# A third place for pair weights, a divided mixing step, denominators from the bank ring, and another order of a pair's products

**Trace summary.** How to read it: one execution, slowest core, us unless ns; L and a number is a source line. 1 busy time by engine, 2 the same in 40 slices (tenths; PEclk the granted TensorE clock), 3 DMA queues, 4 the chain that set the end, 5 groups by cost and what they waited for, 6 DMA issues and landing times.

```text
span 1654.3 us, 26394 instructions; the slowest of 8 cores (1635.1 to 1654.3 us)
## 1 busy us (share of the span) xinstructions
PE 1559.9 (94%) x9024; PEld 826.1 (50%) x9024; DVE 1020.1 (62%) x1825; ACT 492.7 (30%) x890; POOL 118.6 (7%) x227
## 2 busy tenths in 40 slices
PE   8999999899999778879999999799999999999997
PEld 4444566676774333336666564244444444444443
DVE  2875674465467465647666664775655665565488
ACT  2210122222221233237767784322112111211000
POOL 3100001000000000000000000011111111110000
PEclk9999999999999899889999999799999999999999
DMA  9997958998867724257666646145444545446822
GB/s 135 172 178 187 184 86 135 158 147 146 149 155 139 212 52 77 51 123 200 168 159 180 174 97 153 26 77 87 80 77 78 92 87 89 77 77 203 293 102 102
DMA packets 81794, 213.60 MB, mean 129 GB/s; under 512 B 9984, under 2 KB 41472, under 8 KB 74496
## 3 DMA queue, kind: packets, MB, share of 16 engines
q0 software_dynamic: 32112, 110.18, 41.5%
q1 hardware_dynamic: 43024, 95.43, 19.3%
q10 hardware_dynamic: 6528, 6.29, 1.2%
HBM read 286.92 MB, written 43.52 MB: 200 GB/s over the span
## 4 chain that ended last, share of the span: by engine, by line
PE 83%; DMA 7%; DVE 5%; issue 3%; ACT 1%; POOL 1%; DVEq 0%; ACTq 0%; POOLq 0%
PE ps L973 18%; PE ps L1005 10%; PE ps L701 9%; PE ps L782 8%; PE ps L830 7%; PE ps L785 7%; PE ps L1014 6%; PE ps L875 4%; PE ps L853 3%; PE ps L685 3%; PE ps L677 3%; DMA R_P<-wA 3%; DMA R_MG<-wBvg 2%; PE ps L743 1%; DMA R_Y<-xc 1%
## 5 line engine op out<-in xcount | busy, mean ns | idle before, releaser
L701 PE MATMUL ps<-R_XT,R_P 128*128 128x512 bf16 x704 | 203.1, 379 | 0.6 <-ACT R_Y L1060 0.6
L1195 ACT ACTIVATE R_P<-ps 128x512 bf16<-128x512 f32 (+2 forms) x320 | 171.6, 556 | 58.0 <-PE ps L853 48.9
L973 PE MATMUL ps<-R_XT,R_P 128*128 128x512 bf16 x768 | 169.8, 379 | 0.1
L1005 PE MATMUL ps<-R_Y,R_P 128*128 128x512 bf16 x736 | 162.6, 379 | 0.0
L973 PE MATMUL ps<-R_P 128*128 128x512 bf16 x576 | 130.8, 384 | 6.8 <-DVE R_P L1734 6.8
L1607 DVE TENSOR_TENSOR R_P<-R_P 128x512 bf16<-128x512 bf16 (+2 forms) x336 | 116.6, 375 | 31.4 <-ACT R_P L1195 27.3
L973 PEld LDWEIGHTS ps<-R_XT,R_P 128*128 128x128 bf16 x768 | 75.1, 98 | 90.9 <-issue 0.6
L875 PEld LDWEIGHTS ps<-R_MG,R_P 128*128 128x128 bf16 x1152 | 88.0, 98 | 60.1 <-issue 7.4
L875 PE MATMUL ps<-R_MG,R_P 128*128 128x129 bf16 x1152 | 114.5, 220 | 2.8 <-DVE R_P L1607 2.7
L1005 PEld LDWEIGHTS ps<-R_Y,R_P 128*128 128x128 bf16 x736 | 72.0, 98 | 86.9
L853 PE MATMUL ps<-R_P,R_MG 128*128 128x512 bf16 (+3 forms) x432 | 114.7, 308 | 0.3 <-ACT R_P L1195 0.3
(11 more groups left out here) (236 smaller groups left out, 2409.7 us busy)
## 6 DMA issues: line engine op xcount, KB each, us to landing
R_P<-wA POOLq DMA_DIRECT2D x92, 512.0 KB, 7.0
R_P<-wbr POOLq DMA_DIRECT2D x46, 256.0 KB, 4.6
R_MG<-v_scr SPq DMA_DIRECT2D x8, 1056.0 KB, 13.2
wo_scr<-wo POOLq DMA_DIRECT2D x16, 512.0 KB, 13.1
R_MG<-kT_scr SPq DMA_DIRECT2D x8, 1024.0 KB, 8.9
v_scr<-R_P SPq DMA_DIRECT2D x12, 528.0 KB, 12.3
R_Y<-wA POOLq DMA_DIRECT2D x12, 512.0 KB, 11.4
R_Y<-xc POOLq DMA_DIRECT2D x3, 2048.0 KB, 19.4
```

The lines of the kernel that those rows point to most:

```text
L701: i = h.matmul(PS[bank_of[name]][:, :], lhsT=ws[sl][:, kc, :], rhs=xT[:, kc, half * 512:(half + 1) * 512], start=kc == 0, stop=kc == 15)
L973: i = h.matmul(PS[bank][:, :], lhsT=gw[n % 2][:, w, kc, :], rhs=moving[:, kc, :], start=kc == 0 and m not in (3, 4, 5), stop=kc == 7, skip ...
L1005: o = h.matmul(PS[b][:, :], lhsT=wbr_at(n)[:, f, kc, :], rhs=Y[:, br * 8 + kc, half * 512:(half + 1) * 512], start=kc == 0, stop=kc == 7)
L1195: h.activation(out=pT[k % NP][:, 0:w], in_=PS[banks.of("s", hd, ui)][:, 0:w], func=AF.Exp, scale=SCALE_A).then_inc(act_exp.handle, act_exp ...
```

**Timings so far.**

| what | value |
|---|---|
| median of 3 runs | 1669.38 us (1657.39 to 1842.5) |
| profiled execution, its own time | 1655.88 us |
| span of its slowest core (core 0), mean granted clock | 1654.3 us, 0.975 |
| TensorE busy in the span | 1559.9 us (94%) |
| VectorE busy in the span | 1020.1 us (62%) |
| ScalarE busy in the span | 492.7 us (30%) |
| pair stage, 515 to 744 us: TensorE, VectorE busy; clock | 187.30, 131.20 of 229 us; 0.90 |
| memory attention, 985 to 1090 us: TensorE, VectorE busy; clock | 91.45, 65.63 of 105 us; 0.92 |
| gates and branches, 1090 to 1533 us: TensorE busy; clock | 443.00 of 443 us; 1.00 |

**Task.**

```python
proj = x @ w_in
q_a, k_a, v_a, z_a, u_g, v_g, z_g, q_c, z_c, g_logit = jnp.split(proj, split_at, axis=-1)
y_a = _moba_attention(q_a, k_a, v_a) * jax.nn.silu(z_a)
y_g = _spatial_gating(u_g, v_g, w_s, b_s, ln_v_g, ln_v_b) * jax.nn.silu(z_g)
mem_k, mem_v = mem @ w_mem_k, mem @ w_mem_v
y_c = _memory_attention(q_c, mem_k, mem_v) * jax.nn.silu(z_c)
gates = jax.nn.sigmoid(g_logit)
merged = (gates[:, :, 0] * (y_a @ w_branch_attn) + gates[:, :, 1] * (y_g @ w_branch_sgu)
          + gates[:, :, 2] * (y_c @ w_branch_mem))
x = _layer_norm(DN_ALPHA * x + merged @ w_out, ln_g, ln_b)
...
# in _spatial_gating: u = gelu(u); v = layer_norm(gelu(v))
mixed = jnp.einsum('gts,bcsgd->bctgd', w_causal, vc) + b_s.T[None, None, :, :, None]
return u * mixed.reshape(b, s, SGU_WIDTH)
```

**Patch.** Weights of pairs 2 to 12 go round three places instead of two, each in two parts, and a pair's load waits for the end of the pair three before it. The order of a pair's products goes from 1, 2, 0, 3, 4, 6, 5 to 2, 1, 3, 0, 4, 6, 5. The function that finished a mixing half is divided: the bias addition, and the two multiplications; for the first half the multiplications come after `pair_w`. In the memory attention the denominators are computed first and take their bank from a ring, projections are placed otherwise, ScalarE takes all copies of q_c chunks 6 and 7, and the two differences of x are stored in the pair stage and loaded again instead of being computed again.

```diff
-PAIR_ORDER = (1, 2, 0, 3, 4, 6, 5)
+PAIR_ORDER = (2, 1, 3, 0, 4, 6, 5)
...
+BESIDE = dict(zip([(hc, half, mt) for hc in range(2) for half in range(2) for mt in range(2)] + [(2, 0, 0), (2, 1, 0)],
+                  [(name, c, half) for name, c in LATE_CHUNKS[1:] for half in range(2)]))
...
+        mkn = lambda t, m: t.rearrange("p (m k n) -> p m k n", m=m, k=8)
+        pw_slots = [(mkn(P(0, 4096), 4), mkn(P(8, 3072), 3)), (mkn(P(40, 4096), 4), mkn(P(48, 3072), 3)), (mkn(P(60, 4096), 4), mkn(P(14, 3072), 3))]
+        pw = [(mkn(R_Y[:, 8192:12288], 4), mkn(R_Y[:, 12288:15360], 3)), (mkn(R_Y[:, 17408:21504], 4), mkn(R_Y[:, 21504:24576], 3))] + [
+            pw_slots[(n - 2) % 3] for n in range(2, len(PAIRS))]
...
             for n in range(len(PAIRS)):
-                if n < 4:
-                    e.wait_ge(pe_s, (29, 33, 35, 35)[n], 6)
-                    if n == 2:
+                if n < 5:
+                    e.wait_ge(pe_s, (29, 33, 35, 35, 35)[n], 6)
+                    if n == 3:
                         e.wait_ge(dve_s, 35, "22")
+                    if n == 4:
+                        for i in range(2):
+                            e.wait_ge(st_v[i], 5)
                 else:
-                    e.wait_ge(pe_p, n - 2, 5)
+                    e.wait_ge(pe_p, n - 3, 5)
                 for f, (name, c) in enumerate(PAIRS[n]):
                     s = l_pw(n, f)
-                    h.dma_start(out=pw[n][:, 2 * f:2 * f + 2, :, :].rearrange("p m k n -> p (m k) n"), in_=wA[rows_of[name] + c]).then_inc(s.handle, s.up("pair", n, by=16))
-
-            for i in range(2):
-                e.wait_ge(st_v[i], 5)
+                    h.dma_start(out=pw[n][0][:, 2 * f:2 * f + 2, :, :].rearrange("p m k n -> p (m k) n"), in_=wA[rows_of[name] + c]).then_inc(s.handle, s.up("pair", n, by=16))
+
+            e.wait_ge(pe_p, LASTP - 2, 5)
             stream(*FILL[0])
-            e.wait_ge(st_xs)
+            e.wait_ge(st_xs, "all")
...
+            e.wait_ge(dve_xp, 1)
+            h.dma_start(out=xs_s[:, 12288:16384], in_=x12p.rearrange("p k t -> p (k t)")).then_inc(st_xs.handle, st_xs.up("b", by=16))
+            h.dma_start(out=xs_s[:, 16384:20480], in_=x21p.rearrange("p k t -> p (k t)")).then_inc(st_xs.handle, st_xs.up("all", by=16))
...
+            e.wait_ge(pe_proj, "zc", 7, 1)
+            h.dma_start(out=x12, in_=xs_s[:, 12288:16384].rearrange("p (k t) -> p k t", k=8)).then_inc(l_xr[3].handle, l_xr[3].up("x12", by=16))
+            h.dma_start(out=x21, in_=xs_s[:, 16384:20480].rearrange("p (k t) -> p k t", k=8)).then_inc(l_xr[3].handle, l_xr[3].up("x21", by=16))
...
             def score_c(hc, half, mt):
                 for dc in range(2):
                     e.wait_ge(act_kv, "qc", 2 * hc + dc, 0)
-                    e.wait_ge(dve_kv, "qc", 2 * hc + dc, 1)
+                    e.wait_ge(act_kv if hc == 3 else dve_kv, "qc", 2 * hc + dc, 1)
                 e.wait_ge(act_mem, "mk", 7)
-                b = banks.take(e, SIDE if hc < 3 else (3,), ("sc", hc, half, mt), (act_mem, hc, half, mt))
+                b = banks.take(e, SIDE if hc < 3 else (2, 3), ("sc", hc, half, mt), (act_mem, hc, half, mt))
                 for dc in range(2):
                     i = h.matmul(PS[b][:, :], lhsT=mkT[:, 2 * hc + dc, mt * 128:(mt + 1) * 128], rhs=qc[hc][:, dc, half * 512:(half + 1) * 512], start=dc == 0, stop=dc == 1)
                 i.then_inc(pe_mem.handle, pe_mem.up("s", hc, half, mt))
 
-            def pv_c(hc, half, mt):
+            def pv_c(hc, half):
+
                 e.wait_ge(dve_mem, "mv", 7)
-                e.wait_ge(act_mem, hc, half, mt)
-                if mt == 0:
-                    for dc in range(2):
-                        banks.take(e, (dc,), ("oc", hc, half, dc), (dve_mem, hc, half, "o%d" % dc))
-                    banks.take(e, (2,), ("dc", hc, half), (dve_mem, hc, half, "r"))
-                p = pT[hc * 4 % 8 + half * 2 + mt]
+                p = [pT[hc * 4 % 8 + half * 2 + mt] for mt in range(2)]
+                b = banks.take(e, SIDE if hc < 3 else (2, 3), ("dc", hc, half), (dve_mem, hc, half, "r"))
+                for mt in range(2):
+                    e.wait_ge(act_mem, hc, half, mt)
+                    i = h.matmul(PS[b][:, :], lhsT=onesb[:], rhs=p[mt], start=mt == 0, stop=mt == 1)
+                i.then_inc(pe_mem.handle, pe_mem.up("dc", hc, half))
                 for dc in range(2):
-                    h.matmul(PS[dc][:, :], lhsT=mvv[:, mt, (2 * hc + dc) * 128:(2 * hc + dc + 1) * 128], rhs=p, start=mt == 0, stop=mt == 1)
-                i = h.matmul(PS[2][:, :], lhsT=onesb[:], rhs=p, start=mt == 0, stop=mt == 1)
-                i.then_inc(pe_mem.handle, pe_mem.up("pv", hc, half, mt))
-
-            G_BESIDE = {(0, 0): (0,), (0, 1): (1,), (1, 0): (2,), (1, 1): (3, 5)}
+                    banks.take(e, (dc,), ("oc", hc, half, dc), (dve_mem, hc, half, "o%d" % dc))
+                    for mt in range(2):
+                        i = h.matmul(PS[dc][:, :], lhsT=mvv[:, mt, (2 * hc + dc) * 128:(2 * hc + dc + 1) * 128], rhs=p[mt], start=mt == 0, stop=mt == 1)
+                i.then_inc(pe_mem.handle, pe_mem.up("pv", hc, half, 1))
+
+            G_BESIDE = {(0, 0): (0,), (0, 1): (1,), (1, 0): (2,), (1, 1): (3,)}
...
-            side = [(name, c, half) for name, c in LATE_CHUNKS[1:] for half in range(2)]
             for hc in range(4):
                 for half in range(2):
                     for mt in range(2):
                         score_c(hc, half, mt)
-                        if hc < 3 and side:
-                            proj(SIDE, *side.pop(0))
+                        if (hc, half, mt) in BESIDE:
+                            proj(SIDE, *BESIDE[hc, half, mt])
                         for m in G_BESIDE[half, mt] if hc == 3 else ():
                             gate_product(0, m)
-                    pv_c(hc, half, 0)
-                    pv_c(hc, half, 1)
+                    pv_c(hc, half)
 
             for n in range(24):
-                for m in range(7) if n else (4, 6):
+                for m in range(7) if n else (4, 5, 6):
...
+            def beside_in(name, c, half):
+                hs = slice(half * 512, half * 512 + 512)
+                e.wait_ge(pe_proj, name, c, half)
+                if name == "qc":
+                    h.copy(out=qc[3][:, c % 2, hs], in_=PS[banks.of(name, c, half)][:, :]).then_inc(act_kv.handle, act_kv.up(name, c, half))
+                else:
+                    e.wait_ge(dve_fin, c, 1, "y")
+                    h.activation(out=szc(c)[:, hs], in_=PS[banks.of(name, c, half)][:, :], func=AF.Silu).then_inc(act_proj.handle, act_proj.up(name, c, half))
+
+            beside_in("qc", 6, 0)
+            beside_in("qc", 6, 1)
+            for hc in range(3):
+                for half in range(2):
+                    exp_c(hc, half, 0)
+                    exp_c(hc, half, 1)
+                    for mt in range(2):
+                        if (hc, half, mt) in BESIDE:
+                            beside_in(*BESIDE[hc, half, mt])
...
-            def mixed(g, hb):
+            def biased(g, hb):
...
+            def mixed(g, hb):
+
+                cs = slice(hb * 512, (hb + 1) * 512)
+                up = lambda what: dve_mix.up(g, hb, what)
                 e.wait_ge(dve_mix, g, hb, "b")
...
             for n in range(len(PAIRS)):
                 if n in MIX_IN:
-                    mixed(MIX_IN[n], 0)
+                    biased(MIX_IN[n], 0)
                 if n == 2:
                     three_best(0)
                     seen_blocks(0)
                 if n == 3:
                     turned_sel(0)
                 pair_w(n)
+                if n in MIX_IN:
+                    mixed(MIX_IN[n], 0)
                 if n < LASTP:
                     sum_pw(n + 1)
                 pair_direct(n)
                 if n == 1:
                     past_scores(0)
                 if n in MIX_IN:
+                    biased(MIX_IN[n], 1)
                     mixed(MIX_IN[n], 1)
                 pair_summed(n)
...
-                e.wait_ge(pe_mem, "pv", hc, half, 1)
+                e.wait_ge(pe_mem, "dc", hc, half)
                 if half == 1:
                     e.wait_ge(dve_mem, hc, 0, "y1")
                 elif hc >= 1:
                     e.wait_ge(dve_mem, hc - 1, 1, "y1")
                 else:
                     e.wait_ge(dve_fin, 7, 1, "y")
-                h.reciprocal(out=rden[:], in_=PS[2][:, :]).then_inc(dve_mem.handle, up("r"))
+                h.reciprocal(out=rden[:], in_=PS[banks.of("dc", hc, half)][:, :]).then_inc(dve_mem.handle, up("r"))
+                e.wait_ge(pe_mem, "pv", hc, half, 1)
                 e.wait_ge(dve_mem, hc, half, "r")
...
-            def sum_x(i):
-
-                out, a, b = [(x12, x12, x22), (x21, x21, x11)][i]
-                e.wait_ge(pe_proj, "zc", 7, 1)
-                h.tensor_tensor(out=out, in0=a, in1=b, op=ALU.subtract).then_inc(dve_xp.handle, dve_xp.up(2 + i))
```

(29 more changed lines are left out.)

**After the run.** Slower: a run takes 1.7% more time than it did.

| | before | after |
|---|---|---|
| median of 4 runs | 1663.39 us (1655.88 to 1842.5) | 1706.18 us (1685.03 to 1971.17) |
| profiled execution: span of the slowest core | 1654.3 us | 1683.5 us |
| pair stage, first to last product (median of 8 cores) | 218.7 us | 247.9 us |
| from there to the output product (median of 8 cores) | 792.1 us | 788.9 us |

The kernel became slower: the ratio of the times, after to before, is 1.0172, 95% interval [1.0137, 1.0208]. In two of the four runs after, one die's clock was lower than the other's; the ratio leaves such runs out, the median does not. The two runs that the ratio rests on took 1685.03 and 1688.04 us.

The account below looks back on a forecast made before the run. TensorE's 37.0 us of pair-stage waits were laid mostly to VectorE's own order. Eight mixing pairs add 19 us, five others 4 us, memory attention saves 7 us: 16 us over 1656 us, 1672 us; range 1640 to 1690 us.

Parts of the forecast that it names:

- The two costs of the order: Pair stage: first product one place later, about 1.7 us; fourth product waits for the second bank's copy, 0.9 us.
- The third place for weights: Pair stage, VectorE's chain before the weight sums: removes the transfer's 0.8 us there, 14.3 us over the stage.
- The order: Pair stage: about 1.7 us and 0.9 us more in each of eight mixing pairs, 0.9 us in five others.
- The divided mixing step: Mixing pairs: puts two additions of 0.69 us, 1.4 us, between the subtraction and the weight sums on VectorE.
- The memory attention: Memory attention: reciprocal starts earlier and a projection moves beside the second half, about 7 us less.
- the two waits named: Memory attention: waits of 6.8 and 5.3 us, both claimed to shrink.
- The way named for the other side: Pair stage: order hides behind VectorE's waits; the transfer's 14.3 us and half the remaining 37.0 us go; kernel 1630 us.

**Why the prediction was right in direction and too low.**

The main cause of the loss is the new order of a pair's products. It puts the fourth product straight behind the second, where it waits for ScalarE's copy of the second bank, and the first product, whose copy heads VectorE's chain to the bias addition, one place later. With the old order alone put back, the pair stage fell from 247.9 to 218.2 us (218.7 us before the change) and the kernel to 0.9986 of the kernel before; the new order alone, in the kernel before, made it 1.0113 and the stage 16.3 us longer. The other 12.9 us of the stage's loss came with the rest of the change on top of the new order.

The forecast was 16 us more than 1656 us, 1672 us, with a range up to 1690 us and a change within 2% as the likeliest case. The two runs behind the ratio of 1.0172 took 1685.03 and 1688.04 us; the median of all four, 1706.18 us, lies above the range. The ratio lies within the 2% that were held likeliest, though its interval reaches 1.0208. The two costs of the order are the ones forecast, each somewhat larger; the sum was 16 us where the stages show 29.2 - 3.2 = 26.0 us. Term by term:

- **The third place for weights** is the step that failed. The forecast let it take 1.6 us from the chain in each of eight mixing pairs, 12.8 us: the 14.3 us that VectorE waited for transfers, divided by their nine times. In the trace of the kernel before, three of the nine waits, 4.8 us, stood in pairs without mixing, where TensorE did not wait for the bias addition; in the mixing pairs they came to 9.6 us on the slowest core and 4.1 to 8.3 us on the others. With the order and the divided step put back, the pair stage was only 6.5 us shorter than before: VectorE's wait for transfers was gone, but it waited 26.9 us for ScalarE's gate values, against 21.0 us before. These 6.5 us are its worth with the old order. With the new order it had little left to remove: with the new order alone and two places, at most 1.1 us of the wait for transfers was left on any core, as the later first product had taken it up.
- **The order** was forecast at 2.6 us in eight mixing pairs and 0.9 us in five others, 25.3 us. It cost 29.7 us with the rest of the change in place: 14.3 us for the wait for the copy (forecast 13 times 0.9 us, 11.7 us; one wait was about 1.04 us) and 15.4 us for the later first product (forecast 13.6 us). In the kernel before it cost 16.3 us.
- **The divided mixing step** was priced at two operations of 0.69 us in eight pairs, 11.2 us; the forecast called them additions, they are multiplications. It cost 6.0 us in the old order, because the undivided step has a wait for ScalarE of its own in front of the pair's sums. In the new order two rows give an estimate of up to 11 us: from the first bank's copy to TensorE's restart it was 7.86 us with the divided step and 6.45 us with the undivided one. By the figures of the old order, the 5.2 us that this step was priced too high hid most of the 6.3 us that the third place was credited too much; that is luck.
- **TensorE's slower matmuls** were put at nothing. TensorE's busy time in the pair stage rose from 178.1 to 181.7 us (medians of the cores); these 3.6 us are within the terms above.
- **The memory attention** was to give back about 7 us; it and all that follows up to the output product gave 3.2 us (4.3 to 4.8 us in four other kernels with the changed memory attention). Of the two waits named, the one of 5.3 us went, but that of 6.8 us for the first weight sums of the gates stayed, as 7.1 us. Waits of 2.4 us for ScalarE came in.

The way named for the other side, that the order hides behind VectorE's waits and the kernel takes 1630 us, did not come: TensorE waited 13.5 us for the copy in all 13 pairs. VectorE stood 52.0 us before the subtraction on the first bank's copy, against 7.2 us there and 21.0 us for the gate values ahead of it before the change. In the kernel before, with only the order changed, a part of it did hide: there the order cost 16.3 us and not 29.7, as the late first product took up the wait for the transfer.

The Trainium skill (Trainium Architecture — The Big Picture, section Inside one NeuronCore) says that each engine runs its own stream of instructions and meets the others only through semaphores. The traces agree: with the one bias addition put ahead of the weight sums in VectorE's stream, and nothing else changed, TensorE's wait for it went from 47.4 to 18.0 us and the pair stage from 247.9 to 210.1 us.

**What to carry to other kernels.**

Before a buffer is added against a wait for a transfer, look at what stands in front of the waiting engine on the consumer: here 14.3 us of waits for transfers were removed and 6.5 us came of it. What a change brings also depends on its neighbours: with the later first product alone at most 1.1 us of these waits was left, so the buffer had little to remove there. When work is reordered on the engine that sets the pace, follow each of its results to the engine that takes it; a product whose copy heads a chain of some 8 us must come early, and a second accumulation into a bank that is being copied wants another product in between. A wait for a bank can be cured in the program of the engine that empties it: one addition moved ahead in VectorE's program took 37.8 us from the pair stage with the new order left as it was, and the kernel came to 0.9944 of the kernel before.

**What the runs showed of the hardware.**

TensorE's granted clock in three stretches around the pair shown after (columns: window, length, busy time and instructions of PE, PEld, DVE, ACT, POOL, then clock, DMA share, GB/s):

```profile
core 1: us, PE busy (x) PEld busy (x) DVE busy (x) ACT busy (x) POOL busy (x), PEclk, DMA share, GB/s
655.00:662.70 7.70, 6.71 (x35) 2.95 (x33) 1.79 (x4) 4.12 (x6) 0.00 (x0) 1.00 0.67 130
669.25:671.50 2.25, 2.25 (x6) 0.86 (x7) 1.34 (x2) 0.00 (x0) 0.00 (x0) 0.50 0.00 0
671.50:674.60 3.10, 3.10 (x16) 1.33 (x14) 0.69 (x1) 0.00 (x0) 0.00 (x0) 0.80 0.00 0
```

After the wait of 6.28 us the clock is 0.50, the 1.2 GHz level of 2.4 GHz, and the next 16 matmuls take 5.32 us; 16 matmuls took 3.62 us elsewhere in the kernel with the old order put back. The Trainium skill (TensorE: Matmul & The Clock Gate, section What's actually happening) describes such a gate, set by how busy TensorE has been; the rows agree. Not expected was that the much shorter wait did not spare this cost in each pair. In the kernel with the bias addition moved ahead, TensorE's timeline behind two such waits:

```profile
599.63 3.61 PE L844 MATMUL ps<-R_MG,R_P 128*128 128x512 bf16 x16 [2.49 <-DVE R_P L1549]
...
615.68 5.30 PE L844 MATMUL ps<-R_MG,R_P 128*128 128x512 bf16 x16 [2.21 <-DVE R_P L1549]
620.82 1.89 PE L844 MATMUL ps<-R_P 128*128 128x512 bf16 x8
```

Behind the wait of 2.21 us the 16 matmuls take 5.30 us, nearly the 5.32 us behind 6.28 us; behind the wait of 2.49 us they take 3.61 us, with a granted clock of 1.00 from 599.63 to 603.00 us. Of the eight mixing pairs three went at this pace and five took 5.2 to 5.3 us.
